# Alternating the two row halves in the 64-row key products of a chunked RWKV-7 scan

**Profile.** One profiled execution on the slowest core, in us unless ns is written; L12 is line 12 of the kernel. 1 busy time (PEld: TensorE's weight loads), 2 busy tenths in 40 slices (PEclk: granted clock), 3 DMA queues, 4 the chain that ended last, 5 costly groups with the idle time before them and its releaser, 6 DMA issues.

```text
span 646.8 us, 8871 instructions; the slowest of 8 cores (611.3 to 646.8 us)
## 1 busy us (share of the span) xinstructions
PE 577.9 (89%) x2918; PEld 422.9 (65%) x2918; DVE 317.0 (49%) x821; ACT 164.6 (25%) x382; POOL 79.4 (12%) x76
## 2 busy tenths in 40 slices
PE   0789999989999888899879899997997789999994
PEld 0687666666767677887767887885895334444461
DVE  5723331179657567766677578668735220000003
ACT  2812222050144231335243242341112010000001
POOL 0000000010034152024111313140300000000000
PEclk9898888868888879989999799997998979999999
DMA  8968111020410410024000000000202999999700
GB/s 253 314 171 270 33 33 32 1 81 1 130 34 1 122 59 2 2 65 182 1 2 1 2 2 2 1 1 2 99 1 82 311 330 320 323 325 326 257 0 33
DMA packets 25883, 67.96 MB, mean 105 GB/s; under 512 B 1824, under 2 KB 4256, under 8 KB 25712
## 3 DMA queue, kind: packets, MB, share of 16 engines
q1 hardware_dynamic: 25840, 67.39, 32.5%
HBM read 66.86 MB, written 0.52 MB: 104 GB/s over the span
## 4 chain that ended last, share of the span: by engine, by line
PE 78%; DVE 10%; issue 5%; ACT 4%; DMA 1%; DVEq 0%; ACTq 0%; SPq 0%
PE psum L1289 25%; PE psum L1592 12%; PE psum L1416 12%; PE psum L1578 6%; PE psum L1424 3%; DVE arena L1126 3%; PE psum L1353 3%; PE psum L1328 2%; PE psum L1532 2%; PE psum L1251 2%; PE psum L1439 2%; PE psum L1266 1%; PE psum L1340 1%; DVE arena L1088 1%; DMA arena<-in_x 1%
## 5 line engine op out<-in xcount | busy, mean ns | idle before, releaser
L1289 PE MATMUL psum<-arena 128*128 128x130 f32 (+2 forms) x624 | 161.3, 429 | 1.4 <-DVE arena L849 1.4
L1289 PEld LDWEIGHTS psum<-arena 128*128 128x128 f32 x624 | 113.9, 219 | 46.7 <-issue 37.8
L1416 PE MATMUL psum<-arena 128*128 128x128 f32 (+2 forms) x864 | 115.1, 284 | 16.0 <-DVE arena L1126 7.7
L1416 PEld LDWEIGHTS psum<-arena 128*128 128x128 f32 (+1 forms) x864 | 105.5, 196 | 29.4 <-issue 27.4
L1592 PE MATMUL psum<-arena 128*128 128x512 f32 (+1 forms) x192 | 79.9, 572 | 1.7 <-DVE arena L1211 1.7
L546 POOL TENSOR_TENSOR arena<-arena,consts 128x512 f32<-128x512 f32 x45 | 57.1, 1273 | 190.0 <-PE psum L1416 126.1
L1592 PEld LDWEIGHTS psum<-arena 128*128 128x128 f32 x192 | 37.0, 195 | 40.7 <-issue 40.0
L1126 DVE STREAM_TRANSPOSE arena<-arena 32x128 f32<-32x128 f32 x180 | 54.5, 303 | 6.6
L1221 DVE TENSOR_TENSOR arena<-psum,arena 128x512 f32<-128x512 f32 (+1 forms) x6 | 3.9, 648 | 102.6 <-PE psum L1592 102.6
L635 ACT ACTIVATE arena<-psum 128x130 f32<-128x130 f32 (+2 forms) x39 | 13.3, 380 | 129.6 <-PE psum L1289 129.6
L1578 PE MATMUL psum<-arena 128*128 128x512 f32 x88 | 38.8, 593 | 0.8 <-ACT arena L777 0.8
(11 more groups left out here) (243 smaller groups left out, 676.5 us busy)
## 6 DMA issues: line engine op xcount, KB each, us to landing
arena<-in_w_in SPq DMA_DIRECT2D x25, 512.0 KB, 5.6
arena<-in_w_down SPq DMA_DIRECT2D x22, 512.0 KB, 14.8
arena<-in_w_gate SPq DMA_DIRECT2D x5, 2048.0 KB, 20.3
arena<-in_w_up SPq DMA_DIRECT2D x5, 2048.0 KB, 22.9
arena<-in_x SPq DMA_DIRECT2D x8, 512.0 KB, 9.4
arena<-in_w_out SPq DMA_DIRECT2D x8, 512.0 KB, 9.3
arena<-in_rows SPq DMA_DIRECT2D x6, 512.0 KB, 14.3
arena<-in_lora SPq DMA_DIRECT2D x9, 256.0 KB, 6.7
```

What stands on the lines that cost most here:

```text
L1289: mm = pe.matmul(psum[:, 3 * (n % 2) + g, 0:cols], w_ring[n % RING][:, k, :], hT[:, k, first:first + cols], start=(k == 0), stop=(k == KT ...
L1416: mm = pe.matmul(b[0:cols, width * h:width * h + width], left(h), right(h), start=True, stop=True)
```

**Old kernel.**

| | before |
|---|---|
| median of 3 runs | 621.6 us (620.26 to 622.33) |
| span of the profiled execution, slowest core | 646.8 us (8 cores: 611.3 to 646.8) |
| TensorE matmul busy in that span | 577.9 us, 89% |
| VectorE busy | 317.0 us, 49% |
| ScalarE busy | 164.6 us, 25% |

**Task.**

```python
def step(S, inp):
    r_t, w_t, k_t, v_t, a_t, b_t = inp
    sa = jnp.einsum('bhvk,bhk->bhv', S, a_t)
    S_new = S * w_t[:, :, None, :] + sa[..., None] * b_t[:, :, None, :] + v_t[..., None] * k_t[:, :, None, :]
    y = jnp.einsum('bhvk,bhk->bhv', S_new if inclusive else S, r_t)
    return S_new, y
```

**Modification.** The two jobs of a pair (`NK0` and `NK1`, `RR0` and `RR1`) are planned as one step, one after the other. TensorE issues all eight products at the first of them, alternating between the row halves, and each half writes its own bank; at the start it waits for both banks. The read-outs by VectorE stay two, each on its own signal. For the own chunks `RR1` moves up to stand next to `RR0`. The planner's estimate for one such job goes from 0.86 to 0.5, which also shifts the order of other jobs.

```diff
-  [("RR0", g)] * own + [("D4", g), ("G5", g)] + [("RR1", g)] * own +
+  [("RR0", g), ("RR1", g)] * own + [("D4", g), ("G5", g)] +
...
-  "NK0": (0.86, 0, 0.67), "NK1": (0.86, 0, 0.67), ... "RR": (0.86, 0, 0.67)
+  "NK0": (0.5, 0, 0.67), "NK1": (0.5, 0, 0.67), ... "RR": (0.5, 0, 0.67)
...
-                event = lists[rank].pop(0)
-                kind = event[1]
+                for _ in range(2 if lists[rank][0][1] in ("NK0", "RR0") else 1):
+                    event = lists[rank].pop(0)
+                    kind = event[1]
...
-                if kind == "NC":
+                if kind in ("NC", "NK1", "RR1"):
                     return
...
-                def by_head(y, at_y, e):
-                    rows = slice(64 * e, 64 * e + 64)
+                def by_head(y, at_y):
+                    pair = [psum[:, BANK[kind[:2] + str(e), g]] for e in range(2)]
+                    if FORMER[kind[:2] + "1", g]:
+                        taken(pe, FORMER[kind[:2] + "1", g])
                     for j, x in enumerate((key_b, key_k)):
                         for hp in range(2):
-                            mm = pe.matmul(b[:, P * (2 * j + hp):P * (2 * j + hp) + P], x[rows, hp, g], y[rows, hp, at_y], start=True, stop=True)
-                    return mm
+                            for e in range(2):
+                                rows = slice(64 * e, 64 * e + 64)
+                                mm = pe.matmul(pair[e][:, P * (2 * j + hp):P * (2 * j + hp) + P], x[rows, hp, g], y[rows, hp, at_y],
+                                               start=True, stop=True)
+                                if j == 1 and hp == 1:
+                                    mm.then_inc(*scan_done.mark(kind[:2] + str(e), g))
```

More of the change, by code:

```diff
@@ L305, in chain @@
             return ([("NK0", g), ("NK1", g), ("AB", g), ("KV", g), ("NC", g), ("P2", g), ("P4", g)] + [("KAV", g)] * (not own) +
-                    [("P8", g), ("G3", g), ("D3", g), ("G4", g)] + [("RR0", g)] * own + [("D4", g), ("G5", g)] + [("RR1", g)] * own +
+                    [("P8", g), ("G3", g), ("D3", g), ("G4", g)] + [("RR0", g), ("RR1", g)] * own + [("D4", g), ("G5", g)] +
                     [("D5", g), ("G6", g), ("DT6", g)] + ([("KAV", g), ("U", g), ("Y", g)] if own else [("W", g), ("M", g), ("N", g)]))
@@ L374, in order_events @@
                 _, rank, at = min(choices)
-                event = lists[rank].pop(0)
-                kind = event[1]
[L377 to L390, removed]
+                for _ in range(2 if lists[rank][0][1] in ("NK0", "RR0") else 1):
+                    event = lists[rank].pop(0)
+                    kind = event[1]
+                    busy, *takes = WEIGHTS.get(kind) or WEIGHTS[kind[:2] if kind[:2] in WEIGHTS else kind[0]]
+                    if event[0] == "attend" and event[2] < NA_H and kind in ("S", "PV", "PT"):
+                        busy, *takes = {"S": (1.07, 0, 2.0), "PV": (1.07, 0, 0.2), "PT": (0.54, 0.5, 0.4)}[kind]
+                    if kind != "NC":
+                        free["pe"] = max(at, free["pe"]) + busy if busy else free["pe"]
+                    else:
+                        at += 1.4
+                    for engine, weight in zip(("act", "dve"), takes):
+                        if weight:
+                            free[engine] = max(free[engine], at + busy + NEAR) + weight
+                            done[event[1:]] = max(done.get(event[1:], 0.0), free[engine] + NEAR)
+                    if event[0] == "scan" and kind != "NC":
+                        leaves.append(done[event[1:]])
+                    plan.append(event)
             return plan
@@ L1433, in scan @@
                     mm = pe.matmul(b[:, 0:256], gate_in, gate_w, start=True, stop=True)
-                elif kind[:2] in ("NK", "RR"):
-                    mm = by_head(key_a if kind[:2] == "NK" else r_sh, g if kind[:2] == "NK" else g - 7, int(kind[2]))
+                elif kind in ("NK0", "RR0"):
+                    by_head(key_a if kind == "NK0" else r_sh, g if kind == "NK0" else g - 7)
+                    return
                 elif kind in ("AB", "KV"):
```

**Predicted.** TensorE was taken to set the pace most of the time in the scan and attention stage; 11 x 0.87 = 9.6 us saved there, 5 to 6 us arriving, from 621.6 us gave 616.0 us, range 609.5 to 623.0.

**Effect.** Change in run time: +0.54%.

The changed kernel took 623.2 us (median of ten runs) against 619.8 us for the kernel before in the same sessions. In three of the ten runs some cores were in a slower state with a lower clock; the seven others have a median of 622.6 us, and against them the ratio is 1.0054, with a 95% interval of 1.0031 to 1.0078. So the change made the kernel slower by about 3.3 us. The forecast was 616.0 us, faster.

The account below looks back on a forecast made before the run.

Parts of the forecast that it names:

- a pair takes about 1.3 us: 64-row products in the interleaved scan and attention stage: two halves overlapping, counted at about 1.3 us because each record has its own weight load.
- the 9.6 us of the forecast: TensorE time saved on the 64-row products of the scan and attention stage: 11 pairs x 0.87 us.
- 2.17 us for a pair before the change: 64-row products on TensorE: two jobs of eight records, 2 x 1.085 us, before the halves overlap.
- TensorE sets the pace most of the time: Interleaved scan and attention stage: TensorE busy 37.13 and 36.48 of 40 us, VectorE 27.93 and 26.59.
- a bit over half of the 9.6 us (5 to 6 us) arrives at the end: Of the TensorE time saved, 5 to 6 us shortens the kernel, as TensorE waits for VectorE in some places.
- the forecast's way to a slower end: Float32 row halves do not overlap, 11 pairs each wait about 0.75 us more, planner orders worse: about 629 us; slower, chance 0.14.
- its second figure, 624 us with half of the cost hidden: Slower end of the whole kernel if half of the 8 us added to 621.6 us is hidden: 624 us.

**Why the prediction was wrong.**

The main cause: to alternate, a pair must have two PSUM banks free at its start, and it has nothing to read out until its end. In seven of the eleven pairs VectorE has by then not yet read out the bank that the second half needs. Blocks (the four products of one half, then the four of the other) used that time: TensorE made the first half during it, and VectorE read the first half out while TensorE made the second. Alternating, TensorE stood idle before the pairs for 10.2 us (3.7 us with blocks in the same order), then VectorE stood idle until the pair was done, 1.38 us in six of these seven pairs, and in all seven both read-outs were done 0.4 to 0.7 us later. The stage of scans and attention was 274.6 us with alternation in these seven pairs alone, 270.85 us with it in the four others alone, 271.75 us with it nowhere, and 275.1 us with it everywhere, all in the same order of work.

- That the row halves overlap and a pair takes about 1.3 us was right, and a little cautious: a pair took 1.16 us for 16 records at full clock. The eleven pairs fell from 23.1 to 13.7 us of TensorE, compared on cores with a mean granted clock of 0.973 before and 0.962 after. These 9.4 us are nearly the 9.6 us of the forecast; that they are so close has some luck in it, as the forecast took 2.17 us for a pair before the change where it was 2.10 us on average. The Trainium skill, "TensorE: Matmul & The Clock Gate", section "The mechanism", says that a weight load overlaps matmuls in flight where the row groups differ; the trace agrees, 16 records of alternating halves in the 1.16 us that eight of one half took.
- That TensorE sets the pace most of the time, so that a bit over half of the 9.6 us (5 to 6 us) arrives at the end, is the step that failed: the 9.4 us were saved, and the kernel became slower by 0.54%. The step was read from a busy share of about 92%. The share shows how full TensorE is, not that the stage gets shorter when it does less. In the same order of work, on one core with blocks and one alternating, the pairs took 9.2 us less of TensorE, its other work took 6.2 us more at the lower granted clock (0.95 against 0.97), and it was idle for 5.3 us more. In the order of the kernel before, with the second halves moved up to the first and alternating, the pairs took 13.5 us and the time was 1.0018 of the time before, within its interval no change; with the first halves put off instead, so that TensorE waited 6.3 us before the pairs and not 11.9 us, the stage was 271.9 instead of 271.6 us. With half of the read-out of job M (the transition matrices from chunk to chunk) left out, alternating was still not faster than blocks (stages of 270.1 and 268.75 us).
- The wait for the second bank was seen, but only in the forecast's way to a slower end, where it was put at one read-out of 0.75 us for each pair, 8 us in all. The sum was near: the idle time before the pairs rose by 7.8 us. But it fell on some of the pairs, with up to 1.96 us each, because in four of the seven the bank comes free only after the read-out of job M, eight small operations of VectorE that take 2.37 us. That a half which is ready early lets VectorE start early was not seen at all: in the same order VectorE waited 8.5 us for the 64-row products with blocks and 12.8 us alternating.
- The way in which it was to end slower had no overlap of the halves and a worse order in it, and neither happened. The halves overlapped; and the new order with blocks took 0.9994 of the time before (0.9973 to 1.0016), so the order cost nothing that could be measured. That its second figure, 624 us with half of the cost hidden, lies close to the 623.2 us measured is therefore luck.
- The Trainium skill, "TensorEngine Tiling (Array Packing)", section "PSUM Bottleneck", says that tiling speeds up TensorE but not the evacuation of PSUM. The trace agrees: the read-outs of the pairs took 15.6 us of VectorE after the change and 16.3 us before it, while TensorE's products fell from 23.1 to 13.7 us.

The granted clock is a small part. It was 0.95 in the stage of the changed kernel and 0.97 with blocks; with the waits filled by spare products it was back at 0.98 on the core shown, and the stage was still 274.75 us.

What stays open is how the later read-outs become a longer stage. In the new order they end 3.8 us later in all (40.9 against 37.0 us after the jobs before the pairs), about the 3.4 us of the stage. But with half of M's read-out left out they were still 4.2 us later, and the stage only 1.4 us longer, part of which may be the clock; and in the old order, alternating, they ended 42.9 us after those jobs in a stage of 271.6 us, no longer than before the change. Nor is it settled what sets the pace of the stage as a whole: half of M's read-out, 8.3 us of VectorE, was worth 3.0 us with blocks and 5.0 us alternating.

**What to carry to other kernels.**

Two half products that overlapped on TensorE here started together, ended together and held their PSUM banks together; made one after the other, the first filled the wait for the second's bank and was read out while the second was made. Before pairing such halves, look at what the bank of the second half waits for and at when the first read-out can begin, and pair at most where both banks are free anyway; here even that brought nothing clear of the spread over the cores. A TensorE that is busy for nine tenths of a stage need not set its length: 9.4 us less of its work came back here as waits and as a lower granted clock. Look at who waits for whom on both sides of the job that is to get shorter, and compare durations on cores with about the same clock.

**What the runs showed that was not expected.**

Two blocks of different row halves that stand directly one behind the other already overlap in part. In the kernel before, core 5, the pairs of chunks 6 and 7, whose blocks happen to be neighbours, were

```profile
347.29 1.93 PE L1424 MATMUL psum<-arena 64*128 64x128 f32 x16
382.36 1.71 PE L1424 MATMUL psum<-arena 64*128 64x128 f32 x16
```

and not twice the 1.08 us that one block took elsewhere in that kernel. A little of this is only that the last record of one block runs on while the next block starts: the records of a half start 0.11 us apart, so sixteen in a row without any overlap of the halves would take about 2.05 us, by an estimate from these starts and the last record's 0.27 us. The rest is real: in the pair of chunk 7 the first record of the second half starts 0.55 us after the pair's first, ahead of the last three records of the first half. So 0.1 to 0.3 us of what alternating was to bring to a pair was there before it, and where the blocks were neighbours alternating saved 0.55 to 0.8 us of the pair and not 0.87 us.
